# Group sums in blocks of ones, another order at the first input tile, and one adaLN slot moved, in a two-layer encoder kernel

## The diff under test

1. `group_sums(n)` becomes four matmuls with a block of 32 columns of ones as the weights and the sums themselves as the moving operand, each into its own 32 partitions of the bank. So the sum stands in all 128 partitions at once. ACT takes logarithm and exponential in place over the whole view (128x512 or 128x256 where it had 128x4 or 128x2). `group_spread` is gone, and DVE waits for ACT directly.
2. At the first input tile `keep_warm` is called twice, `columns(1)` goes behind the first product, ACT copies `columns(0)` ahead of its exponential, and the cast of the first half of weight slot 0 goes from ACT to DVE.
3. In each layer ("in", 2) no longer takes a slot. In layer 0 a slot is taken in attention, one DVE instruction each at steps 10 and 11 ("att", 0); in layer 1 the slot is taken at ("wo", 0). `K_PE` is one lower, so that all later slots keep their order.
4. In step 2 of layer 0 ACT copies the part of `stream_products(1)` ahead of the exponentials (`take_part`).

```diff
@@ -132,8 +132,7 @@
 SUM_BANK = (6, 6, 4)
-GROUP_TILES = (range(TT), range(TT // 2), range(TT // 2, TT))
-GROUP_AT = (0, TT, TT)
+GROUP_COLUMNS = (slice(0, T), slice(0, SEQ), slice(SEQ, T))
 
@@ -155,7 +154,7 @@
 DVE_SLOTS = [(n, j) for n in range(len(ORDER)) if n not in STREAMED for j in range(KD)]
-K_PE = 2 * KD - 1
+K_PE = 2 * KD - 2
 
@@ -186,16 +185,17 @@
     plan = [(("first", k), k // KD, 1) for k in range(KD - 3, KD)]
-    plan += [(("in", 1), 6, 2), (("in", 2), S_UQ, 1), (("in", 3), S_UQ, 1)]
+    plan += [(("in", 1), 6, 2), (("in", 3), S_UQ, 1)]
     plan += [(("stream", i), S_WO - 1, 1) for i in range(N_PE)]
-    plan += [(("wo", 0), S_WO, 1)]
+    plan += [(("att", 0), S_WO - 1, 1), (("wo", 0), S_WO, 1)]
     ups = [[1, 1, 1, 2, 1, 1, 1, 1], [1, 2, 1, 2, 1, 2, 1, 1], [2, 2, 1, 1, 0, 0]]
...
     plan = [((0,) + key, at, n) for key, at, n in plan]
-    plan += [((1, "in", n), SLOTS + at, takes) for n, at, takes in ((0, 4, 2), (1, 6, 2), (2, S_UQ, 1), (3, S_UQ, 1))]
+    plan += [((1, "in", n), SLOTS + at, takes) for n, at, takes in ((0, 4, 2), (1, 6, 2), (3, S_UQ, 1))]
+    plan += [((1, "wo", 0), SLOTS + S_WO, 1)]
     plan += [((1, "up", 0, i), SLOTS + S_UP[0] + 2 * i, 1) for i in range(GROUPS[0])]
@@ -921,8 +919,9 @@
             columns(0)
+            keep_warm(2, 5)
             column_sums(0)
-            columns(1)
+            keep_warm(6, 5)
 
@@ -940,6 +939,8 @@
                         for t in range(TT):
+                            if t == 1 and k == 0:
+                                columns(1)
                             if t == 2:
@@ -1139,21 +1140,11 @@
                     total = ssum if n == 0 else ssq_b
-                    for t in GROUP_TILES[n]:
-                        at = ps[:, SUM_BANK[n], t:t + 1]
-                        last = mm(at, total[:, t * P:t * P + P], ones[:, 0:1], start=True, stop=n < 2)
-                        if n == 2:
-                            last = mm(at, o_sq[:, 1, t % 2 * P:t % 2 * P + P], ones[:, 0:1], start=False, stop=True)
+                    movs = [total[:, GROUP_COLUMNS[n]]] + ([o_sq[:, 1, :]] if n == 2 else [])
+                    for i, mov in enumerate(movs):
+                        for g in range(4):
+                            last = mm(sum_view(n)[32 * g:32 * g + 32, :], ones[:, 0:32], mov, start=i == 0, stop=i == len(movs) - 1)
                     last.then_inc(group_sum, 1)
-
-                def group_spread(n):
-
-                    pe.wait_ge(group_root, 3 * L + n + 1)
-                    for t in GROUP_TILES[n]:
-                        at = (t - GROUP_TILES[n][0]) * P
-                        last = mm(ps[:, SUM_BANK[n], at:at + P], st_o[:, 0, GROUP_AT[n] + t:GROUP_AT[n] + t + 1].broadcast_to([P, P]),
-                                  ident[:], start=True, stop=True)
-                    last.then_inc(group_full, 1)
 
@@ -1208,15 +1199,11 @@
                         group_sums(0)
-                    if i == NA + 4:
-                        group_spread(0)
                 out_part(L, 0, (2, 3))
-                group_spread(1)
                 outputs(NP - 1)
...
                 out_part(L, 2, range(KD // 2))
-                group_spread(2)
                 out_part(L, 3, range(KD // 2))
@@ -1405,11 +1392,9 @@
                 act.wait_ge(group_sum, 3 * L + n + 1)
-                tiles = GROUP_TILES[n]
-                at = slice(GROUP_AT[n] + tiles[0], GROUP_AT[n] + tiles[-1] + 1)
-                A(st_o[:, 1, at], ps[:, SUM_BANK[n], tiles[0]:tiles[-1] + 1], ACT.Ln, bias=eps[:], scale=1.0 / 512)
+                A(sum_view(n), sum_view(n), ACT.Ln, bias=eps[:], scale=1.0 / 512)
                 nc.scalar.drain()
-                A(st_o[:, 0, at], st_o[:, 1, at], ACT.Exp, scale=-0.5).then_inc(group_root, 1)
+                A(sum_view(n), sum_view(n), ACT.Exp, scale=-0.5).then_inc(group_root, 1)
 
@@ -1467,16 +1452,15 @@
             nc.scalar.drain()
+            take_columns(0)
             A(sums, sums, ACT.Exp, scale=-0.5).then_inc(roots_full, 2)
-            take_columns(0)
-            act.wait_ge(slot_free, 1)
-            act.wait_ge(raw_landed[0], 16)
-            nc.scalar.copy(w_hi[:, 0, 0:SLOT // 2], w_raw[:, 0, 0:SLOT // 2]).then_inc(first_half_hi, 1)
             act.wait_ge(scale_bias_ready, 1)
...
             first_hi(0)
+            act.wait_ge(slot_free, 1)
+            act.wait_ge(raw_landed[0], 16)
+            nc.scalar.copy(w_hi[:, 0, SLOT // 2:], w_raw[:, 0, SLOT // 2:]).then_inc(hi_done, 1)
             take_columns(1)
-            nc.scalar.copy(w_hi[:, 0, SLOT // 2:], w_raw[:, 0, SLOT // 2:]).then_inc(hi_done, 1)
             for k in range(KD - 1):
@@ -1593,6 +1577,13 @@
 
+                def take_part(h):
+
+                    act.wait_ge(ada_streamed, 2 * (h + 1))
+                    if h >= 3:
+                        act.wait_ge(stream_full, h - 2)
+                    nc.scalar.copy(part_sb(h), ps[:, QT_BANK, 0:SEQ]).then_inc(part_taken, 1)
+
                 take_values(0)
@@ -1602,16 +1593,15 @@
                         take_transposes(i - 2)
+                    if L == 0 and i == 2:
+                        take_part(i - 1)
                     if i < NP:
...
                               ACT.Exp, bias=nmx[:, i, c:c + 1], accum_out=rsum[:, i, c:c + 1]).then_inc(exp_ready, 1)
-                    if L == 0 and 0 <= i - 1 < 4 * len(STREAMED):
-                        act.wait_ge(ada_streamed, 2 * i)
-                        if i - 1 >= 3:
-                            act.wait_ge(stream_full, i - 3)
-                        nc.scalar.copy(part_sb(i - 1), ps[:, QT_BANK, 0:SEQ]).then_inc(part_taken, 1)
+                    if L == 0 and i != 2 and 0 <= i - 1 < 4 * len(STREAMED):
+                        take_part(i - 1)
                     if i == 1:
@@ -1871,7 +1861,7 @@
                 if e % (KD // 2) == 0:
-                    dve.wait_ge(group_full, 3 * L + e // (KD // 2) + 1)
+                    dve.wait_ge(group_root, 3 * L + e // (KD // 2) + 1)
                 V.scalar_tensor_tensor(out=o_t[:, k, c], in0=o_t[:, k, c], scalar=par[:, L, PC_GOUT + k:PC_GOUT + k + 1],
@@ -1950,6 +1940,9 @@
             dve.sem_inc(scale_bias_ready, 1)
+            dve.wait_ge(slot_free, 1)
+            dve.wait_ge(raw_landed[0], 16)
+            V.tensor_copy(w_hi[:, 0, 0:SLOT // 2], w_raw[:, 0, 0:SLOT // 2]).then_inc(first_half_hi, 1)
             for k in range(KD):
@@ -2184,6 +2177,10 @@
                         pad_c()
+                    if L == 0 and NA + 2 <= i < NA + 2 + NSEQ:
+                        n, j = DVE_SLOTS[taken[0]]
+                        ada_part(n, j, i - NA - 2, ada_prod)
+                        taken[0] += ADA_TAKES[(L, "att", 0)] * (i - NA - 1) // NSEQ
                     if NA + 4 <= i < NP:
```

2 lines of the change are left out of this document (removed).

## The computation

```
mod = silu(c) @ w_ada[l] + b_ada[l]      # six vectors of 1024: shift, scale, gate, twice
h = rms_norm(x, g_attn) * (1 + scale_a) + shift_a
q_a, k_a, v_a, c_q, c_kv, k_r = split(h @ w_in)
o_a = attention of 8 heads on q_a, k_a, v_a (rotary, grouped)
o_b = attention of 8 heads on latents c_q, c_kv (through w_uq, w_ukv) and k_r
o = concat(rms_norm(o_a, g_out_a), rms_norm(o_b, g_out_b)) @ w_o
x = x + gate_a * o
h = rms_norm(x, g_ffn) * (1 + scale_f) + shift_f
u = depthwise_conv(h @ w_up);  val, gate = split(u)
x = x + gate_f * ((silu(gate) * val) @ w_down)
```

## Baseline

| | |
|---|---|
| median of three runs | 1143.45 us (1143.17 to 1143.75) |
| profiled execution, its own time | 1144.52 us |
| span of the profiled execution | 1142.6 us |
| granted TensorE clock, mean over the span | 0.997 of full |
| busy share of the span | PE 98%, PEld 82%, DVE 64%, POOL 51%, ACT 45% |
| HBM read | 144.32 MB, mean 128 GB/s |

### One profiled run, no edit

One profiled execution on the slowest core, in us unless ns is written; L12 is line 12 of the kernel. 1 busy time (PEld: TensorE's weight loads), 2 busy tenths in 40 slices (PEclk: granted clock), 3 DMA queues, 4 the chain that ended last, 5 costly groups with the idle time before them and its releaser, 6 DMA issues.

```text
span 1142.6 us, 18708 instructions
## 1 busy us (share of the span) xinstructions
PE 1123.7 (98%) x6280; PEld 935.3 (82%) x6280; DVE 731.1 (64%) x1417; ACT 513.8 (45%) x949; POOL 586.6 (51%) x791
## 2 busy tenths in 40 slices
PE   8999999999999999999999999999999999999998
PEld 6796678998888888888899867798888888888887
DVE  3798676668766778777579887666774144412445
ACT  5637774344422443134444587535442244323442
POOL 2553344545455544655648445354555555555554
PEclk9999999999999999999999999999999999999999
DMA  9946611224455354544424320121443223223212
GB/s 373 351 152 191 234 38 57 93 77 149 182 194 191 129 184 159 210 156 142 138 84 139 116 77 31 56 75 57 165 136 103 92 92 110 92 92 97 82 61 75
DMA packets 44456, 149.45 MB, mean 131 GB/s; under 512 B 5344, under 2 KB 7008, under 8 KB 44256
## 3 DMA queue, kind: packets, MB, share of 16 engines
q1 hardware_dynamic: 43808, 148.17, 37.8%
q10 hardware_dynamic: 576, 0.36, 0.1%
HBM read 144.32 MB, written 2.10 MB: 128 GB/s over the span
## 4 chain that ended last, share of the span: by engine, by line
PE 48%; issue 19%; POOL 16%; POOLq 6%; DVE 5%; DMA 2%; ACT 2%; DVEq 1%; SPq 0%; ACTq 0%
POOL w_lo L660 15%; PE ps L779 13%; PE ps L785 13%; PE ps L780 13%; POOLq L662 5%; PE ps L1094 3%; PE ps L1108 2%; PE ps L1127 2%; DVE ada_prod L1702 1%; DMA ada_raw<-ada_slots 1%; DMA w_raw<-w_slots 1%; POOL spare_lo L672 1%; DVE prob L2151 1%; PE ps L1169 1%; ACT prob L1608 1%
## 5 line engine op out<-in xcount | busy, mean ns | idle before, releaser
L660 POOL TENSOR_TENSOR w_lo<-w_raw,w_hi 128x256 fp32r<-128x256 f32 (+3 forms) x694 | 522.7, 784 | 433.4 <-ACT w_hi L1385 416.7
L779 PE MATMUL ps<-h_hi,w_hi 128*128 128x512 f32 (+1 forms) x832 | 307.6, 370 | 3.0 <-DVE h_lo L1789 1.9
L780 PE MATMUL ps<-h_lo,w_hi 128*128 128x512 f32 (+1 forms) x832 | 306.7, 369 | 0.0
L785 PE MATMUL ps<-h_hi,w_lo 128*128 128x512 f32 (+1 forms) x832 | 306.6, 369 | 0.0
L1385 ACT CAST w_hi<-w_raw 128x1024 fp32r<-128x1024 f32 (+2 forms) x169 | 172.9, 1027 | 190.4 <-PE ps L779 187.9
L2226 DVE SCALAR_TENSOR_TENSOR u_sb<-ps,par,u_sb 128x510 f32<-128x510 f32 x176 | 131.7, 748 | 102.5 <-ACT u_sb L1654 89.0
L779 PEld LDWEIGHTS ps<-h_hi,w_hi 128*128 128x128 f32 x832 | 156.8, 188 | 30.3 <-DVE h_lo L1789 2.7
L785 PEld LDWEIGHTS ps<-h_hi,w_lo 128*128 128x128 f32 x832 | 156.8, 188 | 26.3
L780 PEld LDWEIGHTS ps<-h_lo,w_hi 128*128 128x128 f32 x832 | 156.8, 188 | 26.0
L779 PE MATMUL ps<-a_hi,w_hi 128*128 128x512 f32 (+1 forms) x400 | 145.7, 364 | 0.0
L780 PE MATMUL ps<-a_lo,w_hi 128*128 128x512 f32 (+1 forms) x400 | 145.4, 364 | 0.0
(11 more groups left out here) (219 smaller groups left out, 1531.7 us busy)
## 6 DMA issues: line engine op xcount, KB each, us to landing
w_raw<-w_slots SPq DMA_DIRECT2D x152, 512.0 KB, 3.5
ada_raw<-ada_slots SPq DMA_DIRECT2D x88, 512.0 KB, 4.3
w_raw<-w_slots SPq DMA_DIRECT2D x16, 384.0 KB, 3.1
first_raw<-first_slots SPq DMA_DIRECT2D x8, 512.0 KB, 14.3
w_raw<-w_slots SPq DMA_DIRECT2D x8, 416.0 KB, 4.4
x<-x_t SPq DMA_DIRECT2D x4, 512.0 KB, 5.5
qr<-q_rot SPq DMA_DIRECT2D x16, 128.0 KB, 4.1
c_all<-c_wide SPq DMA_DIRECT2D x1, 1024.0 KB, 14.9
```

Source lines behind the costliest of these rows:

```text
L660: nc.gpsimd.tensor_tensor(w_lo[:, j, c], w_raw[:, j, c], w_hi[:, j, c].bitcast(F32), ALU.subtract)
L779: hh = mm(out, stat[0], mov[0], start=first, stop=False)
L780: hl = mm(out, stat[0], mov[1], start=False, stop=False)
L785: return mm(out, stat[1], mov[0], start=False, stop=last)
```

## Measured

New time over old: 0.9949, so faster.

The changed kernel takes 1137.58 us (median of 5 runs, 1137.43 to 1138.05) where the kernel before takes 1143.45 (5 runs, 1142.82 to 1143.75): 5.87 us less, ratio 0.9949, 95% interval 0.9938 to 0.996. The forecast was 1136.6.

The account below looks back on a forecast made before the run. PE, busy 98% of the span, bounds the kernel; 3.3 + 1.6 + 0.6 + 1.2 + 0.1 = 6.8 us takes the median from 1143.45 to 1136.6 us. Own range 1135.3 to 1138.0; 8 times in 10, 1134.4 to 1139.8.

Parts of the forecast that it names:

- part 1, sums and spreads: Group sums in attention, both layers: 4.14 us of PE work replaced by 2.5 a layer; 3.3 us won, bounds 2.1 and 3.7.
- part 3, latents of layer 0: Without its slot there, PE's 1.7 us wait for ct_lo goes; DVE moves up only about 1.6 us, so 1.6 won.
- part 3, layer 1: Latents of layer 1 without the slot and the vector's closing step: 0.6 us won, bounds 0.4 and 1.5.
- part 4, early copy: Layer 0 attention: PE's 1.22 us wait for a copy behind four exponentials goes; gain 1.2 us, bounds 0.8 and 1.2.
- part 2, start: First stage: PE's lead at tiles 1 to 5 is lost at tiles 6 and 7, DMA being full; gain 0.1 us.
- the slot in attention: Layer 0, one 1.23 us DVE instruction at each of two steps: cost 0, up to 2.5 us if cover were gone.
- The round of 0.50 us: Group sums: four blocks run beside each other, so a round over 256 columns takes 0.50 us; five rounds a layer.
- the passage price: Group sums: up to 0.2 us for each passage between tiling modes; left out of the 3.3 us forecast.
- bound with six passages at 0.2 us: Group sums, low bound: six passages not there before cost 1.2 us, leaving a gain of 2.1.
- the landing of slot 3: Start: weight slot 3's transfer lands by what DMA has queued ahead, so issuing sooner doesn't help; tile 6 needs it.
- attention gives it back: Rival: DVE instructions or later exponentials put DVE's chain on PE's path; price 1.1 to 2.5 us, about 1139.0; 18%.
- the moved loads in the queue: Layer 0 attention: adaLN ring load waits for DVE at step 11, weight slot loads queue behind it; cost 0.

Follow-up runs that it names:

- Part 2 alone: The kernel before with only the edits at the first input tile (keep_warm calls, columns(1) behind the first product, cast on DVE): 1142.91 us, ratio 0.9994.

## Afterwards

### Why the prediction was right, and where it was not

The direction, most of the mechanisms and the size were right to 1 us: 6.8 forecast, 5.9 measured. That it came so close is in part luck: two terms were too large and the slot's cost was left out, 1.7 us together, and the term for layer 1 was 0.6 too small. The terms, with what the leads show:

| term | forecast | by the leads |
|---|---|---|
| part 1, sums and spreads | 3.3 | 2.7 |
| part 3, latents of layer 0 | 1.6 | 1.2 |
| part 3, layer 1 | 0.6 | 1.2 |
| part 4, early copy | 1.2 | 1.3 |
| part 2, start | 0.1 | 0.0 |
| the slot in attention | 0 | -0.7 |
| sum | 6.8 | 5.8 |

(The terms are rounded one by one; unrounded they add up to 5.77.) To this come 1.2 us at the half tiles, which differ from one execution to the next and are no part of the change. The profile of before had the long `h_lo` in both layers, that of after in neither, so the spans differ by 7.0 and the medians by 5.9. It can also account for the 1.07 us by which the profiled execution of before lay above its median, which the prediction subtracted without a cause; that was not shown. Over the twelve profiles of kernels with the split in its old place the long form stands at 9 of 24 places.

**The sums (3.3, measured 2.7).** The round of 0.50 us from the earlier trace rows holds where it was needed most: sum 0 took 1.00. The step that failed is the sentence by which the passage price was waved off: that the outputs ahead of most sums already write 64-row blocks. That is so for sum 0 alone. Sum 1 stands behind full products and ahead of full transposes, sum 2 between full products, and there the passages cost 0.2 and 0.4 us (one block of 128 against four of 32). Against the forecast that is 0.3 us a layer, since its price of 0.50 for a round already lay above the 0.43 of one full block at sum 1. The Trainium skill's rule (TensorEngine Tiling (Array Packing), Key Properties), by which each change of the mode drains the engine, agrees with sums 1 and 2, and with sum 0, where both forms stand between two changes and cost the same. The prediction's bound with six passages at 0.2 us, 2.1 us, was too low; it doesn't say which six, and sums 1 and 2 of two layers have eight.

**Latents of layer 0 (1.6, measured 1.2).** The wait of 1.71 went, and DVE's limit by `va` was foreseen: it was 1.61 us ahead at `ct_kv` (91.65 before, 90.04 after). It then lost 0.4 us ahead of the query copy, where it waits 0.66 us in place of 0.29; so the wait ahead of the first `stream_products` did not stay at 0.78 but grew to 1.17. What DVE waits for there is not named by the profile and was not settled.

**Layer 1 (0.6, measured 1.2).** The lead grew by more than the 0.38 us in the list, and the measured value lies inside the bounds of 0.4 to 1.5. How much of it is part 3's own stays open. The first of the two adaLN instructions behind the keys took 1.62 us in the profile of before, with 0.67 idle ahead of it, and 1.29 with 0.32 after. Part 2 alone has the short form too, and its lead grew by 0.67 there with no edit in that layer. Of the four profiles without part 3 one has the short form, of the ten with it all have. So either 0.6 us of the 1.2 is the collision with GpSimd, and the forecast of 0.6 was right, or part 3 brings the short form with it.

**The copy (1.2, measured 1.3) and the start (0.1, measured 0)** came as forecast, the start for the reason given: the landing of slot 3 did not move by more than 0.03 us. Tile 1 was early by 0.64 us, not by over a microsecond: the wait of 1.20 us went, but PE then waits 0.90 us for `h_lo` ahead of its first product (16.21 us). Nothing hangs on it.

**The slot in attention (0, measured -0.7).** This was the wrong step: "DVE stood idle for 1.12 us ahead of the maxima of step 11", and so "cost 0". The cover was counted for one instruction of 1.23 us at one step. It took 1.68 beside GpSimd, it stands at two steps, and the second one lies in the step that part 1 makes 1.1 us shorter. The three together are the 4.5 us that DVE had idle in steps 11 to 14. The rival *attention gives it back* names this mechanism; it came true for one layer and at step 17, with 0.7 us for a price of 1.1 to 2.5. The experiments show it from three sides: neither part makes the wait alone, both together make it, and the slot two steps sooner takes it away. The slot at output tile 0 of layer 1 cost nothing, and the moved loads in the queue made no wait of PE that its list shows.

**The range.** The low ends of the forecast's terms add up to 2.1 + 1.6 + 0.4 + 0.8 + 0.1 = 5.0 us, so its own range reached to 1138.4 and not to 1138.0. The measured 1137.58 lies inside either.

### What to carry to other kernels

When two edits of one change meet on the same stretch (one gives an engine more to do, one makes the step shorter), cost them together: idle time ahead of an instruction is cover only for the schedule in which it was read. Compare two traces by the lead of equal instructions along the bounding engine; it puts each microsecond at its place, and shows what a difference of spans owes to one execution. Before splitting a small product into column blocks, look at what stands on both sides of it: between full products one full block was 0.2 to 0.4 us cheaper here. And where two profiles differ at a place that no edit touches, take that difference off the account before crediting an edit with it: here it was 0.6 us a place at the half tiles and 0.67 in the latents of layer 1.
